# Mamba-2 stage of a hybrid decoder step: convolutions two tiles behind their input, norm parts in pairs, four PSUM banks in one turn, POOL's scan operations in pieces of 512 columns

**Trace summary.** How to read it: one execution, slowest core, us unless ns; L and a number is a source line. 1 busy time by engine, 2 the same in 40 slices (tenths; PEclk the granted TensorE clock), 3 DMA queues, 4 the chain that set the end, 5 groups by cost and what they waited for, 6 DMA issues and landing times.

```text
span 3092.2 us, 49394 instructions; the slowest of 8 cores (3068.6 to 3092.2 us)
## 1 busy us (share of the span) xinstructions
PE 2457.6 (79%) x17279; PEld 1571.7 (51%) x17324; DVE 1409.1 (46%) x2477; ACT 1135.6 (37%) x1922; POOL 694.4 (22%) x515
## 2 busy tenths in 40 slices
PE   2899899666989998878878778786663349996998
PEld 0365555323656665555646556564542225663665
DVE  0663431156744122655565555556774324314422
ACT  1522430253243133654554644545431234204311
POOL 0100000000000000644554544445444500000000
PEclk9999999877989999999999999998886669997999
DMA  9479263895636568356555555555557563334331
GB/s 239 102 205 155 77 123 109 162 196 109 89 91 141 133 203 275 131 167 198 184 187 171 176 178 179 194 167 167 163 201 225 218 143 55 69 69 143 70 68 55
DMA packets 132596, 463.06 MB, mean 150 GB/s; under 512 B 11251, under 2 KB 60147, under 8 KB 109443
## 3 DMA queue, kind: packets, MB, share of 16 engines
q1 hardware_dynamic: 113334, 318.62, 31.9%
q0 software_dynamic: 19024, 141.29, 23.9%
HBM read 521.62 MB, written 72.93 MB: 192 GB/s over the span
## 4 chain that ended last, share of the span: by engine, by line
PE 60%; DMA 12%; DVE 9%; issue 8%; ACT 8%; SPq 1%; POOL 1%; DVEq 0%; ACTq 0%; POOLq 0%
PE bank L915 15%; PE bank L925 14%; PE bank L1269 5%; PE bank L1327 4%; PE bank L843 4%; PE bank L1488 3%; PE bank L896 3%; DMA sb_arena<-wsc 3%; PE bank L788 2%; DMA sb_arena<-xsc 2%; PE bank L1299 2%; PE bank L1283 2%; PE bank L1309 2%; DMA ssm_s<-sb_arena 1%; DMA sb_arena<-w_ada 1%
## 5 line engine op out<-in xcount | busy, mean ns | idle before, releaser
L915 PE MATMUL bank<-sb_arena 128*128 128x384 bf16 (+1 forms) x3072 | 504.3, 326 | 48.9 <-ACT sb_arena L725 25.3
L925 PE MATMUL bank<-sb_arena 128*128 128x384 bf16 (+1 forms) x3072 | 486.3, 317 | 2.1 <-DMA sb_arena<-w_all 1.9
L915 PEld LDWEIGHTS bank<-sb_arena 128*128 128x128 bf16 x3072 | 306.5, 100 | 245.7 <-issue 79.5
L925 PEld LDWEIGHTS bank<-sb_arena 128*128 128x128 bf16 x3072 | 300.1, 98 | 173.7 <-issue 2.8
L950 DVE SCALAR_TENSOR_TENSOR sb_arena<-bank,sb_arena 128x384 bf16<-128x384 f32 (+1 forms) x384 | 204.2, 535 | 308.0 <-ACT sb_arena L938 308.0
L525 POOL DMA_DIRECT2D sb_arena<-w_all x88 | 49.6, 565 | 1294.2 <-PE bank L915 630.3
L685 ACT ACTIVATE sb_arena<-sb_arena 128x384 bf16<-128x384 f32 (+1 forms) x240 | 112.1, 501 | 606.1 <-DVE sb_arena L769 460.6
L1269 PE MATMUL bank<-sb_arena 128*128 128x259 bf16 (+1 forms) x2304 | 297.1, 276 | 46.9 <-ACT sb_arena L1353 18.2
L769 DVE SCALAR_TENSOR_TENSOR sb_arena<-bank,sb_modT,sb_arena 128x384 f32<-128x384 f32 x144 | 82.2, 573 | 448.4 <-PE bank L925 382.0
L938 ACT ACTIVATE sb_arena<-bank 128x384 f32<-128x384 f32 (+1 forms) x384 | 180.1, 471 | 280.3 <-PE bank L915 276.0
L1269 PEld LDWEIGHTS bank<-sb_arena 128*128 128x128 bf16 x2304 | 218.1, 100 | 119.0 <-issue 82.5
(11 more groups left out here) (167 smaller groups left out, 3580.3 us busy)
## 6 DMA issues: line engine op xcount, KB each, us to landing
sb_arena<-wsc SPq DMA_DIRECT2D x360, 512.0 KB, 6.2
sb_arena<-w_all POOLq DMA_DIRECT2D x88, 1024.0 KB, 12.2
sb_arena<-w_ada SPq DMA_DIRECT2D x48, 1024.0 KB, 11.5
wsc<-w_all POOLq DMA_DIRECT2D x20, 1024.0 KB, 15.7
sb_arena<-sst SPq DMA_DIRECT2D x16, 1024.0 KB, 5.5
ssm_s<-sb_arena POOLq DMA_DIRECT2D x16, 1024.0 KB, 4.8
sb_arena<-xsc SPq DMA_DIRECT2D x9, 1024.0 KB, 9.6
xsc<-sb_arena POOLq DMA_DIRECT2D x8, 1024.0 KB, 8.4
```

The lines of the kernel that those rows point to most:

```text
L915: i = P.matmul(banks[bk][:, 0:tok(u)], lhsT=held[k][:, j % 4, kc, :], rhs=h_s[u % 3][:, kc, 0:tok(u)], start=(kc == 0), stop=(kc == KC - 1))
L925: i = P.matmul(banks[bk][:, 0:tok(u)], lhsT=held[c][:, kc, :], rhs=hid_s[u % 3][:, kc, 0:tok(u)], start=(kc == 0), stop=(kc == 31))
```

**Starting point.**

| | us |
|---|---|
| median of 3 runs | 3288.94 |
| lowest, highest run | 3087.14, 3411.33 |
| the profiled execution, its own time | 3093.28 |
| its span (slowest of 8 cores; others from 3068.6) | 3092.2 |
| TensorE matmuls busy | 2457.6 (79%) |
| VectorE, ScalarE, POOL busy | 1409.1, 1135.6, 694.4 |
| from 1700 to 1850 us: TensorE, VectorE, ScalarE, POOL busy of 150 | 117.78, 81.49, 81.79, 74.03 |
| granted TensorE clock and DMA share in that stretch | 0.97, 0.53 |

**Task.**

```python
def mamba2_mixer(h, conv_state, ssm_state, w_in, conv_w, conv_b, dt_bias, a_log, d_skip, norm_g, w_out):
    zxbcdt = h @ w_in                              # z 2048, xBC 4096, dt 32 columns
    xp = jnp.concatenate([conv_state, xbc], axis=1)
    conv = conv_b + xp[:, 0:l] * conv_w[0]         # 4 taps along the tokens
    for k in range(1, CONV_W):
        conv = conv + xp[:, k:k + l] * conv_w[k]
    xbc_c = jax.nn.silu(conv)
    ...
    y, new_ssm = ssd_scan(xs, dt, a, bm, cm, ssm_state)
    y = y + xs * d_skip[:, None]
    y = y.reshape(bsz, l, D_INNER) * jax.nn.silu(z)
    yg = rms_norm(y.reshape(bsz, l, SSM_GROUPS, D_INNER // SSM_GROUPS), norm_g.reshape(SSM_GROUPS, -1))
    return yg.reshape(bsz, l, D_INNER) @ w_out, new_conv, new_ssm

def ssd_scan(x, dt, a, bm, cm, state0):            # chunks of 128 tokens
    ...
    acum = jnp.cumsum(da, axis=2)
    decay = jnp.exp(jnp.where(causal, seg, -jnp.inf))
    cb = jnp.einsum('bctgn,bcsgn->bctsg', cm, bm)
    y_diag = jnp.einsum('bctsgr,bcsgrp->bctgrp', cb[..., None] * decay, xdt)
    chunk_states = jnp.einsum('bcsgn,bcsgrp->bcgrpn', bm, xdt * decay_to_end[..., None])
    # then the state is carried from chunk to chunk: carry * chunk_decay + chunk_states
```

**Change tried.** Tile idx is now followed by the convolution of two tiles back for "b" (it was one back) and, for "x", by the one whose second input is tile idx - 2 (it was idx - 1). The 4 banks for tiles and convolutions are handed out in one turn, where tiles had 2 and convolutions 2. VectorE's eight norm parts come in pairs, each pair after a tile's copy, the last pair one step later. POOL's operations on 1024 or 2048 columns in the scan become operations of 512 columns; each semaphore is raised by the last piece. The order of the weight transfers follows `conv_after`.

```diff
     def p2_mm(self):
         self.mm2 += 1
-        return (self.mm2 - 1) % 2
+        return (self.mm2 - 1) % 4
 
     def p2_conv(self):
-        self.conv += 1
-        return 2 + (self.conv - 1) % 2
+        return self.p2_mm()
...
 def conv_after(idx):
 
-    if 1 <= idx <= 16:
-        return ("b", idx - 1)
-    if idx > 16 and idx % 2 == 0:
-        return ("x", idx // 2 - 1)
+    if 2 <= idx <= 17:
+        return ("b", idx - 2)
+    if idx > 18 and idx % 2 == 1:
+        return ("x", (idx - 3) // 2)
     return None
...
@@ pool_rda
-        G.tensor_tensor(out=rda[:, pr % 2, :].rearrange("p (h t) -> p h t", t=128), in0=lt_(n).unsqueeze(1).broadcast_to([128, 8, 128]),
-                        in1=sm[n % 2][:, 1, pr * 8:(pr + 1) * 8].unsqueeze(2).broadcast_to([128, 8, 128]), op=ALU.mult).then_inc(
-            g_rda.s, g_rda.up(n, pr))
+        for h4 in range(2):
+            i = G.tensor_tensor(out=rda[:, pr % 2, h4 * 512:(h4 + 1) * 512].rearrange("p (h t) -> p h t", t=128),
+                                in0=lt_(n).unsqueeze(1).broadcast_to([128, 4, 128]),
+                                in1=sm[n % 2][:, 1, pr * 8 + 4 * h4:pr * 8 + 4 * h4 + 4].unsqueeze(2).broadcast_to([128, 4, 128]), op=ALU.mult)
+        i.then_inc(g_rda.s, g_rda.up(n, pr))
...
@@ pool_std
-        G.tensor_tensor(out=ST[:].rearrange("p (h e) -> p h e", e=HD), in0=ST[:].rearrange("p (h e) -> p h e", e=HD),
-                        in1=sm[n % 2][:, 6, :].unsqueeze(2).broadcast_to([128, NH, HD]), op=ALU.mult).then_inc(g_std.s, g_std.up(n))
+        for q in range(4):
+            STq = ST[:, q * 512:(q + 1) * 512].rearrange("p (h e) -> p h e", e=HD)
+            i = G.tensor_tensor(out=STq, in0=STq, in1=sm[n % 2][:, 6, q * 8:(q + 1) * 8].unsqueeze(2).broadcast_to([128, 8, HD]), op=ALU.mult)
+        i.then_inc(g_std.s, g_std.up(n))
...
@@ pool_xdtd: for each half hf, one operation of 1024 columns
+            for q in range(2 * hf, 2 * hf + 2):
+                i = G.tensor_tensor(out=xdtd[:, q * 512:(q + 1) * 512].rearrange("p (h e) -> p h e", e=HD),
+                                    in0=xdt[:, q * 512:(q + 1) * 512].rearrange("p (h e) -> p h e", e=HD),
+                                    in1=sm[n % 2][:, 4, q * 8:(q + 1) * 8].unsqueeze(2).broadcast_to([128, 8, HD]), op=ALU.mult)
+            i.then_inc(g_xdtd.s, g_xdtd.up(n, hf))
...
@@ dve_step
         elif u == 2:
-            for g in range(8 if n > 0 else 0):
-                dve_norm(n - 1, g)
-                if g % 3 == 2:
-                    tile()
+            for g in range(0, 6, 2):
+                tile()
+                if n > 0:
+                    dve_norm(n - 1, g)
+                    dve_norm(n - 1, g + 1)
         elif u == 3:
+            tile()
+            if n > 0:
+                dve_norm(n - 1, 6)
+                dve_norm(n - 1, 7)
             tile()
             dve_mask(n, 0)
```

More of the change, by code:

```diff
@@ L89, in __init__ @@
         self.mm2 = 0
-        self.conv = 0
     def next_mm(self):
```

**Forecast.** TensorE, in program order, was taken as the Mamba-2 stage's limit. Waits of 106.3 us scaled to some 123, half counted: 3093.28 - 62 gives about 3031 us, 8 times in 10 between 2975 and 3095.

**Effect.** Faster: a run takes 3.8% less time than it did.

The changed kernel took 2973.73 us (median of 4 runs, lowest 2969.02); the profiled execution is the one of 2969.02 us. In some executions, one of these four (3302.88 us) and two of the four of the kernel before, the cores of one die show a lower granted clock and take longer, so every ratio, and every time given from here on, is of the other executions alone. The kernel before had 3087.14 and 3095.1 us in them. The ratio is 0.9615, 95% interval 0.9576 to 0.9655: 3.9% faster, about 119 us. The forecast was 3031 us with a range from 2975 to 3095.

A forecast was written before the change was run, and what follows sets the result against it.

The forecast's parts named there:

- TensorE is the limit there, and its waits for copies and banks are time: Mamba-2 stage: TensorE limits but is not full, busy 117.78 of 150 us; in program order each wait delays all behind.
- One more tile of distance and the early copy together make the convolutions' wait for the copy nearly vanish: Convolutions waiting for VectorE's copy of their input: 38.2 and 32.9 us over 900 us should nearly vanish.
- The copy ahead of the norm parts shortens the wait: On VectorE, the copy stood behind three norm parts taking 5.91 us beside POOL; issuing it ahead of each pair helps.
- Four banks take the bank waits of z and output-projection tiles: Four banks in one turn take most bank waits in runs of z and output tiles; listed waits 19.9 and 15.3 us.
- POOL pays for its short operations, about 4 us a chunk: Splitting POOL's 1024-column operations costs 546 ns more per pair, roughly 4 us per 128-token chunk, mostly where POOL is idle.
- The price taken: POOL operation of 512 columns assumed at about 1279 ns, against 2012 ns for 1024 columns.
- VectorE in exchange waits for shorter operations: VectorE, in return for POOL's extra cost, waits for shorter POOL operations; no size was given.
- Half of the waits is realised: Of some 123 us of TensorE waits over the stage, half was counted as gained, 62 us.
- The four waits that it added up: TensorE's convolutions waiting for copies (38.2, 32.9 us), output-projection and xBC tiles for banks (19.9, 15.3): 106.3 us over 900 us.
- The next waits: On TensorE, transposes of the normed rows, weight transfers and ScalarE's exponentials become the next wait; only half is realised.
- ScalarE's SiLU stayed a wait: Where xBC tiles and convolutions alternate, each kind still gets two banks, so convolutions' waits for SiLU stay; no size given.
- The strongest way to the other side: POOL's 4 us a chunk reach the path in all 17 chunks, 68 us, about 3160 us; over 2% slower: chance 0.09.

**Why the direction was right and the size only half.**

The main cause of the measured 3.9% is that VectorE's copies of the xBC tiles now come early and that TensorE has four banks to run ahead into. The order of copies and norm parts, together with the four banks and with nothing else changed, gave a ratio of 0.9707 (0.9687 to 0.9728): 2.9 of the 3.9 points. Alone they gave 1.2 points (0.9878) and 0.95 points (0.9905), so they help each other, though the intervals leave the excess of 0.8 points only just clear. The waits show why: a late copy stops TensorE in two ways. A convolution needs the copy as its input, and the next tile needs the bank that the copy frees. With four banks alone the second kind was all but gone, and the convolutions still waited 49.8 and 42.9 us for the copy. With the early copy alone the convolutions' waits fell from 76.6 to about 25 us in one stretch of 850 us, but with two banks for tiles the output-projection tiles kept their wait for a bank (20.2 us), and z tiles got one of 23.6 us.

- **TensorE is the limit there, and its waits for copies and banks are time: right for the whole change.** Over the whole execution those waits fell from 152.8 to 17.1 us, and the span fell by 124.2 us. It does not hold for each wait by itself: with the distance alone put back, 54.4 us of waits for copies stood where the changed kernel has 1.0 us, other waits were shorter in turn, and the ratio was 0.9637 instead of 0.9615.
- **One more tile of distance and the early copy together make the convolutions' wait for the copy nearly vanish: right, but the distance brought no time.** The two waits for the copy fell from 86.8 to 2.3 us. With the distance alone changed the kernel took 3098 and 3104 us, no faster than before. The convolutions' waits went, but the dt tile (36.9 us) and the xBC tiles (29.7 us) then waited for the same copies, for their bank's sake, and waits for weights, ScalarE and the state update grew. Taken out of the changed kernel, the distance cost nothing that can be told from the spread (0.9637 against 0.9615). For the distance the argument looked at the copy as an input only.
- **The copy ahead of the norm parts shortens the wait: right, and this is the part that pays.** With the old order put back into the changed kernel the ratio was 0.9727 instead of 0.9615, and z tiles waited 34.0 us for copies.
- **Four banks take the bank waits of z and output-projection tiles: right in kind, too small in size.** It was priced at the 19.9 and 15.3 us that the list of waits showed between 1400 and 2300 us. With two banks for each kind put back into the changed kernel the ratio went to 0.9853, 2.4 points. Those two waits came back (21.3 and 19.3 us), and with them one that the kernel before did not have: z tiles waited 34.2 us for the bank of a copy. That it had been hidden behind the convolutions' own wait is the likely reading; no run shows it apart.
- **POOL pays for its short operations, about 4 us a chunk: right in kind, too large in size.** POOL's busy time rose from 694.4 to 758.9 us. With POOL's long operations put back it was 710.7 us, so the short ones cost 48.2 us, 2.8 us for each of 17 chunks. The price taken, 1279 ns for 512 columns, came from another operation; the decay-matrix operation of 512 columns took 1128 ns on average, and it took 2012 ns for 1024.
- **VectorE in exchange waits for shorter operations: right, but given no time.** VectorE was busy 31.2 us less with the short operations (1404.1 against 1435.3 us). Its multiplication of x by dt took 2476 ns on average, and 4008 ns with POOL's long operations put back, and the kernel then had 0.9675 instead of 0.9615. The intervals of these two overlap. The same step beside the order and the banks alone goes the same way (0.9707 without it, 0.9637 with it); there the intervals lie just apart, but the two kernels ran on different chips. So the split gives about 0.6 to 0.7 points, at the edge of what the spread lets one tell.
- **Half of the waits is realised: too little.** The forecast took 123 us of waits and counted 62. The four waits that it added up were 126.6 us over the whole execution (47.5, 39.3, 21.6, 18.2), so that term was well sized; two rows of the same kind that it left out added 26.2 us (13.7 and 12.5). Of these 152.8 us all but 17.1 went, and after what other waits took back 90 us stayed, about three fifths; shorter matmul time (16.4 us) and small rows (18 us) made up the rest of the 124.2 us. So of the 62 us by which the spans' difference exceeds the 62 counted, about 13 come from the rows left out, 14 from the share and 34 from what the sum had no term for. The next waits were named rightly in part: weight transfers took back 24.9 us and the state update 13.4 us. The transposes of the normed rows took nothing back; their wait fell from 27.6 to 19.9 us. ScalarE's SiLU stayed a wait, as said, and grew by 7.2 us.
- **The strongest way to the other side,** POOL's extra time on the path, 68 us, did not occur: TensorE's waits for POOL's decay matrices rose from 2.8 to 7.0 us.

The traces show the mechanism by which a POOL operation holds VectorE. Before the change, VectorE's multiplication of x by dt was issued while a POOL operation of 2048 columns ran, and ended 2.15 us after it:

```profile
1810.32 5.38 DVE L1600 TENSOR_TENSOR sb_arena<-sb_arena 128x2048 bf16<-128x2048 f32 x1
```

```profile
1809.93 3.62 POOL L1678 TENSOR_TENSOR sb_arena<-sb_arena 128x2048 f32<-128x2048 f32 x1 [3.29 <-ACT sb_arena L1564]
```

POOL's operation ended at 1813.55 us (1809.93 + 3.62), VectorE's at 1815.70. In another chunk VectorE's had begun first:

```profile
1743.68 2.28 DVE L1600 TENSOR_TENSOR sb_arena<-sb_arena 128x2048 bf16<-128x2048 f32 x1
...
1744.06 5.38 POOL L1678 TENSOR_TENSOR sb_arena<-sb_arena 128x2048 f32<-128x2048 f32 x1 [1.15 <-ACT sb_arena L1564]
```

Here VectorE's took 2.28 us, and POOL's took 5.38 us instead of 3.62. In both chunks the operation that began first took the shorter time, and the other took longer by about what was left of the first. The Trainium skill, "SBUF — State Buffer", section "SBUF: two separate sides", says that a VectorE operation with two SBUF inputs and a GpSimd (POOL) operation that reads SBUF compete for a shared port pair, that this pair is an exclusive lock, and that the one that starts first has it for the whole instruction. By that rule, a shorter POOL operation shortens what VectorE can wait for; the traces of this case agree, with 2476 against 4008 ns. VectorE's longest multiplication of x by dt took 4.2 us more than its shortest with POOL's long operations put back, and 0.5 us more with the short ones.

**What to carry to other kernels.**

A PSUM tile that another engine copies out is two things to TensorE, an input for what follows and a bank that has to come free: moving the reader further back can help only if there is a free bank to run ahead into, and here it gained nothing clear of the spread even with four banks. So put the copy ahead of the slow work on the copying engine first, pool the banks of all kinds into one turn, and only then think of distance. And count a wait as time only when nothing waits right behind it: here 54.4 us of waits could be had or spared at nearly the same time of the kernel. Where POOL and VectorE both work from SBUF at the same time, a long POOL instruction held VectorE for up to about its own length in these traces, and cutting it can pay although POOL gets busier.

**What was not expected of the hardware.**

- POOL's multiplication by a broadcast operand cost 1128 ns on average for 512 columns and 2012 ns for 1024 (`pool_rda`, all chunks of each kernel). Cutting it in two added 12%; another operation's price would have given 27%.
- How widely VectorE's 2048-column multiplication spreads: 2278, 4369 and 6515 ns (minimum, median, maximum) with POOL's long operations put back into the changed kernel, and 2277, 2530 and 2790 ns in the changed kernel.
- The granted TensorE clock did not fall when TensorE became busier: the medians of the two dies were 0.911 and 0.912 before, and 0.917 and 0.915 after.
